# A two-layer trunk kernel: first stage reordered, gates by sigmoid in the last head, pooling widths paired, a fourth gate buffer

### What is the reference?

```
h = rms_norm(x, g0);  q, k, v, u, g = split(h @ w_in_even)      # x: (2048, 2048) f32 per core
a  = stick_breaking_attention(q, k, v)                          # 8 heads of 128: sigmoid, running product over keys
po = multiscale_pool(u)        # 4 groups of 256 channels, windows 2, 4, 8, 16, then a 256x256 linear and a scale
x1 = x + rms_norm((concat[a, po] * silu(g)) @ w_out_even, g1)
h  = rms_norm(x1, g2);  hc, bc, cc, ga, gb, g = split(h @ w_in_odd)
c_out = bc * conv3(cc * hc)
d  = silu(layer_norm(conv31(ga * sigmoid(gb)) + bias))
out = x1 + rms_norm((concat[c_out, d] * silu(g)) @ w_out_odd, g3)
```

### What does the change do?

First stage: seven x buffers instead of three (four of them in the part of R1 that is not yet written), the square and the normalization of tile n+1 issued ahead of the transposes of tile n, both evictions of a transpose on VectorE, and the gate units of block 0 issued one per tile. The norm's gain is loaded as one row and spread over the partitions by a matmul with ones. Loads of x and of pieces of the gate weights wait for one another. Last head: the 16 gate units use Sigmoid on ScalarE and a product on VectorE instead of Silu, and run in the last 36 of its 40 steps; the pooling weights and two of the four pooling projections are loaded there. Pooling: the passes take windows (16, 2) and (8, 4) instead of (2, 4) and (8, 16), and the last small product is issued inside the output phase's first tile. Second layer: each convolution unit is issued one GLU unit later; a fourth gate buffer is added; the LayerNorm's sums are formed after the first unit of the second gate block instead of after its last; the first short-convolution weights are loaded after the sixth gate block instead of before the second, and the second after the last LayerNorm product.

```diff
...
+        def tr_pe(xn, xnb, b0, b1):
+            for hf, bk in enumerate((b0, b1)):
+                pv = banks[bk].bitcast(BF16)
+                fns = [lambda q=q: T.transpose(pv[:, q * 128:(q + 1) * 128],
+                                               xn[:, (hf * 8 + q) * 128:(hf * 8 + q + 1) * 128], identb[:])
+                       for q in range(8)]
+                k.op(pe, fns, reads=[xnb, cb_], writes=[bankb[bk]])
+
+        def ev_dve(dst, i, dstb, b0, b1):
+            for hf, bk in enumerate((b0, b1)):
+                src = banks[bk].bitcast(BF16).rearrange("p (a b) -> p a b", a=8)
+                k.op(dve, lambda: V.tensor_copy(out=dst[:, hf * 8:hf * 8 + 8, i * 128:(i + 1) * 128], in_=src),
+                     reads=[bankb[bk]], writes=[dstb[i][hf]])
...
+        grow, growb = place("grow", [1, 2048], F32, 16384)
+        ones1, ones1b = place("ones1", [1, 128], F32, 78688)
...
+        for j in range(4):
+            xt.append((nc.alloc_sbuf_tensor_at("xq%d" % j, [128, 2048], F32, offset=R1o + 32768 + 8192 * j), Buf()))
+        for c in range(8, 16):
+            for tg in range(4):
+                yb[c][tg].old = [xt[3 + (c - 8) // 2][1]]
+        xc = [k.chan() for _ in range(7)]
...
-        def st_norm(n):
+            t, tb = xt[n % 7]
+            k.dma(sp, [(t[:], x_in[i * 128:(i + 1) * 128, :])], xc[n % 7], writes=[tb])
+
+        def st_sq(n):
             i = 15 - n
-            t, tb = xt[n % 3]
+            t, tb = xt[n % 7]
             xnt, xnb = xn[n % 2]
-            k.op(act, lambda: A.activation(out=xnt[:], in_=t[:], func=AF.Square, accum_out=stat[:, i:i + 1]),
-                 reads=[tb], writes=[xnb, ssb[i]])
+            k.op(act, lambda: A.activation(out=sqd[:], in_=t[:], func=AF.Square, accum_out=stat[:, i:i + 1]),
+                 reads=[tb], writes=[sqdb, ssb[i]])
             rstd_of(stat[:, i:i + 1], stat[:, 16 + i:17 + i], ssb[i])
+
+        def st_stt(n):
+            i = 15 - n
+            t, tb = xt[n % 7]
+            xnt, xnb = xn[n % 2]
             k.op(dve, lambda: V.scalar_tensor_tensor(out=xnt[:], in0=t[:], scalar=stat[:, 16 + i:17 + i], in1=gpre[:],
-                                                     op0=MUL, op1=MUL), reads=[tb, ssb[i], gpreb], writes=[xnb])
-            tr_evac(xnt, xnb, R0, i, h0b, (2 * n) % 4, (2 * n + 1) % 4)
-
-        for n in range(3):
+        st_load(0)
+        k.dma(sp, [(grow[:], gb_d[0][0:1, :])], gch, writes=[growb])
+        load_consts()
+        for n in range(1, 4):
             st_load(n)
+        k.op(pool, lambda: G.memset(ones1[:], 1.0), writes=[ones1b])
+        gpq = [gpreb.sub() for _ in range(4)]
+        for q in range(4):
+            k.op(pe, lambda: T.matmul(banks[4 + q], lhsT=ones1[:], rhs=grow[:, q * 512:(q + 1) * 512], start=True,
+                                      stop=True), reads=[growb, ones1b], writes=[bankb[4 + q]])
...
+        sqd, sqdb = place("sqd", [128, 2048], BF16, 73728)
         wg0, wg0b = wgs[0]
+        wg1, wg1b = wgs[1]
+        wpb1 = [wg1b.sub() for _ in range(4)]
+        wpc1 = [k.chan() for _ in range(4)]
+
+        def kview(src, p_):
+            return src[p_ * 4:p_ * 4 + 4].rearrange("dc p c -> p dc c")
+
         for p_ in range(4):
-            pool.wait(xt[min(p_, 2)][1].w)
-            k.dma(pool, [(wg0[:, p_ * 4:p_ * 4 + 4, :], w0g[0][p_ * 4:p_ * 4 + 4].rearrange("dc p c -> p dc c"))],
-                  wpc[p_], writes=[wpb[p_]])
+            pool.wait(xt[p_ // 2][1].w)
+            k.dma(pool, [(wg0[:, p_ * 4:p_ * 4 + 4, :], kview(w0g[0], p_))], wpc[p_], writes=[wpb[p_]])
+        for n in range(4, 7):
+            sp.wait(wpb[n - 3].w)
+            st_load(n)
+        k.dma(sp, [(fm[:], fm_d)], k.chan(), writes=[fmb])
+        pend = []
+
+        def g0_bank(cc, tg):
+            return 2 + ((3 - tg) * 4 + cc) % 6
+
+        def g0_act(tg):
+            for cc in range(4):
+                bk = g0_bank(cc, tg)
+                k.op(act, lambda: A.activation(out=y0(cc, tg * 512, (tg + 1) * 512), in_=banks[bk], func=AF.Silu),
+                     reads=[bankb[bk]], writes=[yb[cc][tg]])
+
+        def first_piece(p_):
+            for cc in range(4):
+                bk = g0_bank(cc, 3)
+                fns = [lambda dc=dc: T.matmul(banks[bk], lhsT=wg0[:, dc, cc * 128:(cc + 1) * 128],
+                                              rhs=R0[:, dc, 1536:2048], start=(dc == 0), stop=(dc == 15))
+                       for dc in range(p_ * 4, p_ * 4 + 4)]
+                k.op(pe, fns, reads=[wpb[p_]] + tgb(h0b, 3), writes=[bankb[bk]])
+            if p_ == 3:
+                g0_act(3)
+
+        def g0_unit(cc, tg):
+            proj(g0_bank(cc, tg), wg0, wg0b, cc * 128, R0, tgb(h0b, tg), tg * 512)
+            if cc == 3:
+                g0_act(tg)
+
+        st_sq(0)
+        st_stt(0)
         for n in range(16):
-            st_norm(n)
-            if n + 3 < 16:
-                st_load(n + 3)
-            if n == 4:
-                gate_load(1, wgs[1][0], wgs[1][1], wgc[1])
+            i = 15 - n
+            if n + 1 < 16:
+                st_sq(n + 1)
+                st_stt(n + 1)
+            tr_pe(xn[n % 2][0], xn[n % 2][1], 0, 1)
+            ev_dve(R0, i, h0b, 0, 1)
+            if n + 7 < 16:
+                st_load(n + 7)
+            if 4 <= n < 8:
+                pool.wait(xt[n % 7][1].w)
+                k.dma(pool, [(wg1[:, 4 * (n - 4):4 * (n - 4) + 4, :], kview(w0g[1], n - 4))], wpc1[n - 4],
+                      writes=[wpb1[n - 4]])
+            if pend:
+                pend.pop(0)()
             if n % 4 == 3:
                 tg = 3 - n // 4
                 if tg == 3:
-                    for p_ in range(4):
-                        for cc in range(4):
-                            bk = 4 + cc
-                            fns = [lambda dc=dc: T.matmul(banks[bk], lhsT=wg0[:, dc, cc * 128:(cc + 1) * 128],
-                                                          rhs=R0[:, dc, 1536:2048], start=(dc == 0), stop=(dc == 15))
-                                   for dc in range(p_ * 4, p_ * 4 + 4)]
-                            k.op(pe, fns, reads=[wpb[p_]] + tgb(h0b, 3), writes=[bankb[bk]])
-                            if p_ == 3:
-                                k.op(act, lambda: A.activation(out=y0(cc, 1536, 2048), in_=banks[bk], func=AF.Silu),
-                                     reads=[bankb[bk]], writes=[yb[cc][3]])
-                    for b_ in wpb:
-                        for s_, t_ in b_.r.items():
-                            wg0b.r[s_] = t_
+                    pend += [lambda p_=p_: first_piece(p_) for p_ in range(4)]
                 else:
-                    for cc in range(4):
-                        gate_unit(0, wg0, wg0b, cc, tg, 4 + cc)
+                    pend += [lambda cc=cc, tg=tg: g0_unit(cc, tg) for cc in range(4)]
+        for f in pend:
+            f()
         gate_load(2, wgs[0][0], wgs[0][1], wgc[0])
-        for cc in range(4):
-            for tg in (3, 2, 1, 0):
-                gate_unit(1, wgs[1][0], wgs[1][1], cc, tg, next_bank(4, 8))
+        for p_ in range(4):
+            for u, (tg, cc) in enumerate((t_, c_) for t_ in (3, 2) for c_ in range(4)):
+                bk = (2 + u) % 8
+                fns = [lambda dc=dc: T.matmul(banks[bk], lhsT=wg1[:, dc, cc * 128:(cc + 1) * 128],
+                                              rhs=R0[:, dc, tg * 512:(tg + 1) * 512], start=(dc == 0), stop=(dc == 15))
+                       for dc in range(p_ * 4, p_ * 4 + 4)]
+                k.op(pe, fns, reads=[wpb1[p_]] + tgb(h0b, tg), writes=[bankb[bk]])
+                if p_ == 3:
+                    k.op(act, lambda: A.activation(out=y0(4 + cc, tg * 512, (tg + 1) * 512), in_=banks[bk],
+                                                   func=AF.Silu), reads=[bankb[bk]], writes=[yb[4 + cc][tg]])
+        nb["n"] = 2
+        for tg in (1, 0):
+            for cc in range(4):
+                gate_unit(1, wg1, wg1b, cc, tg, next_bank(0, 8))
...
+                    g3sg = []
+
                     def g3_unit(cc, tg):
-                        gate_unit(3, g3["t"], g3["b"], cc, tg, pj_bank())
+                        if not g3sg:
+                            g3sg.extend(place("g3s", [128, 512], F32, 65600 + 2048 * j) for j in range(2))
+                        bk = pj_bank()
+                        c = 12 + cc
+                        sg, sgb = g3sg[tg % 2]
+                        proj(bk, g3["t"], g3["b"], cc * 128, R0, tgb(h0b, tg), tg * 512)
+                        k.op(act, lambda: A.activation(out=sg[:], in_=banks[bk], func=AF.Sigmoid),
+                             reads=[bankb[bk]], writes=[sgb])
+                        k.op(dve, lambda: V.tensor_tensor(out=y0(c, tg * 512, (tg + 1) * 512), in0=banks[bk],
+                                                          in1=sg[:], op=MUL),
+                             reads=[bankb[bk], sgb], writes=[yb[c][tg]])
 
```

(130 more changed lines are left out.)

### What does the profiler show before the change?

The page is one execution under the profiler, slowest core; times in us unless marked ns, Lnnn a source line. Parts: engine busy times, 40 slices in busy tenths (PEclk is TensorE's granted clock), DMA queues, the critical chain, the costliest instruction groups (busy, mean ns, idle before and its releaser), DMA issues.

```text
span 2425.7 us, 39685 instructions; the slowest of 8 cores (2416.0 to 2425.7 us)
## 1 busy us (share of the span) xinstructions
PE 2231.6 (92%) x13732; PEld 1178.2 (49%) x13732; DVE 1017.5 (42%) x1236; ACT 763.6 (31%) x1424; POOL 617.9 (25%) x612
## 2 busy tenths in 40 slices
PE   3449999999999977989999999999899999999997
PEld 2224456666677643434444455554344444444443
DVE  2320027877777633583444322223743232232222
ACT  3331115555555674113333222223300000002221
POOL 0000005555555532112333233341000000002333
PEclk9669999999999988999999999999999999999999
DMA  9214202222222023284444442346452222472434
GB/s 213 87 69 61 26 1 28 28 28 28 28 28 36 12 27 62 35 118 143 139 139 140 79 70 44 61 70 92 96 90 37 35 35 35 70 105 109 170 139 157
DMA packets 124305, 180.15 MB, mean 74 GB/s; under 512 B 22736, under 2 KB 104912, under 8 KB 113360
## 3 DMA queue, kind: packets, MB, share of 16 engines
q0 software_dynamic: 99296, 71.83, 22.4%
q1 hardware_dynamic: 24816, 105.78, 13.4%
HBM read 199.08 MB, written 33.55 MB: 96 GB/s over the span
## 4 chain that ended last, share of the span: by engine, by line
PE 82%; DVE 5%; DMA 4%; ACT 3%; issue 3%; POOL 1%; SPq 1%; DVEq 0%; ACTq 0%; POOLq 0%
PE ps L265 40%; PE ps L680 17%; PE ps L432 8%; PE ps L450 5%; PE ps L814 3%; PE ps L526 3%; PE ps L514 2%; PE ps L491 2%; DVE xn L339 2%; PE ps L278 1%; ACT xn L336 1%; DMA yp<-Rc 1%; DMA pw<-pw 1%; DMA xr<-x1s 1%; DVE PA L608 1%
## 5 line engine op out<-in xcount | busy, mean ns | idle before, releaser
L265 PE MATMUL ps<-R,w1s 128*128 128x512 bf16 x2048 | 442.2, 379 | 0.0
L506 POOL TENSOR_TENSOR At<-Cr 128x512 bf16<-128x512 f32 (+1 forms) x320 | 289.9, 911 | 383.0 <-DVE Cr L502 303.3
L265 PE MATMUL ps<-R,wg 128*128 128x512 bf16 x1472 | 332.7, 388 | 12.1 <-ACT gs L861 9.2
L265 PEld LDWEIGHTS ps<-R,w1s 128*128 128x128 bf16 x2048 | 200.4, 98 | 241.6
L432 PE MATMUL ps<-R,wh 128*128 128x512 bf16 x1024 | 252.0, 379 | 0.0
L700 POOL TENSOR_TENSOR xr<-xr,tmp 128x512 f32<-128x512 f32 x128 | 162.2, 1267 | 345.3 <-DVE tmp L697 172.4
L502 DVE TENSOR_TENSOR_SCAN Cr<-ps,Cr,zer 128x512 f32<-128x512 f32 (+1 forms) x192 | 207.8, 1082 | 86.2 <-ACT ps L497 65.6
L265 PEld LDWEIGHTS ps<-R,wg 128*128 128x128 bf16 x1472 | 145.6, 100 | 191.4 <-issue 29.4
L497 ACT ACTIVATE ps<-ps 128x512 f32<-128x512 f32 (+1 forms) x320 | 166.0, 519 | 199.6 <-PE ps L491 103.5
L265 PE MATMUL ps<-R,w1c 128*128 128x512 bf16 x1024 | 225.7, 379 | 1.9 <-DVE tmp L697 1.9
L502 DVE TENSOR_TENSOR_SCAN Cr<-ps,zer 128x512 f32<-128x512 f32 (+3 forms) x128 | 143.4, 1122 | 79.2 <-ACT ps L497 65.5
(11 more groups left out here) (115 smaller groups left out, 2427.3 us busy)
## 6 DMA issues: line engine op xcount, KB each, us to landing
xt<-x SPq DMA_DIRECT2D x16, 1024.0 KB, 6.4
xr<-x SPq DMA_DIRECT2D x16, 1024.0 KB, 7.8
x1s<-xr SPq DMA_DIRECT2D x16, 1024.0 KB, 5.5
w1s<-w1s POOLq DMA_DIRECT2D x8, 2048.0 KB, 17.1
xr<-x1s SPq DMA_DIRECT2D x16, 1024.0 KB, 7.0
out<-xr SPq DMA_DIRECT2D x16, 1024.0 KB, 4.8
wh<-w0h POOLq DMA_DIRECT2D x8, 1536.0 KB, 15.7
w1c<-w1c POOLq DMA_DIRECT2D x8, 1024.0 KB, 12.5
```

The source lines that it names most:

```text
L265: fns = [lambda dc=dc: T.matmul(banks[b][:, 0:n], lhsT=w[:, dc, c0:c0 + 128], rhs=rhs[:, dc, lo:lo + n], start=(dc == 0), stop=(dc == 15)) ...
L506: k.op(pool, lambda: G.tensor_tensor(out=a[:, 0:n], in0=C[:, 512 * c:512 * c + n], in1=C[:, 512 * c + 1:512 * c + 1 + n], op=SUB), reads=[ ...
```

### What were the times without the change?

| what | value |
|---|---|
| time, median of 3 runs | 2429.54 us |
| profiled execution: its own time / span of the slowest core | 2427.19 us / 2425.7 us |
| spans of the 8 cores | 2416.0 to 2425.7 us |
| TensorE busy | 2231.6 us, 92% |
| VectorE, ScalarE, GpSimd busy | 1017.5, 763.6, 617.9 us |
| TensorE on the chain that ended last | 82% |
| TensorE busy in 0 to 30, 30 to 60, 60 to 90, 90 to 120 us | 3.73, 19.75, 7.46, 17.61 us |
| TensorE busy in 120 to 150, 150 to 180, 180 to 210 us | 17.37, 9.40, 25.65 us |
| DMA share in 0 to 30, 30 to 60, 60 to 90 us | 0.91, 0.98, 0.36 |
| GpSimd's DMA queue (weights, cast to bf16): bytes, share of the span | 71.83 MB, 22.4% |
| SyncE's DMA queue (x and other f32 data): bytes, share of the span | 105.78 MB, 13.4% |

### Faster or slower?

The edit saved 5.4% of the run time.

The changed kernel takes 2296.87 us in its fastest run and 2297.70 us in the profiled one, against 2429.24 us (median) before: a ratio of 0.9459, 95% interval 0.9431 to 0.9486, or about 131 us less. The forecast was 2300 us, with a range of 2272 to 2332. Runs in which the cores of one die show a clearly lower granted clock take longer whatever the kernel and are left out (two of the changed kernel's four), and of the profiled run of the serial first stage only cores 4 to 7 are read for the same reason.

The account below looks back on a forecast made before the run. The prediction took the kernel, where the change acts, to be bound by TensorE waiting, not working. First stage 80, last head 18 and smaller waits 30 sum to 128 us off 2429.5: about 2300 us, range 2272 to 2332.

Parts of the forecast that it names:

- First stage, 80 us forecast: First stage: transposes wait 105.3 us for normalized tiles; overlapping engines leaves about 25 us of waiting, 80 us gained.
- Last head, 18 us forecast: Last head: Sigmoid for both removes table loads, 18.0 us each way; head becomes bound by TensorE, 18 of 36 us counted.
- Pooling, 17.7 us forecast: Pooling: waits go almost whole, 9.0 us for weights loaded during the last head, 8.7 us for VectorE in the wide pass.
- Gate buffer, 9.2 us forecast: Second layer: TensorE's 9.2 us wait for the gate buffer goes almost whole, with the sums ten microseconds earlier.
- the chain that sets the end: Whole kernel: the forecast claimed nothing added sits on this chain, so the summed gain of 128 us would hold.
- the first convolution's reload: First convolution: the 4.7 us wait for its reload goes almost whole, one of the smaller waits.
- the strongest way to end slower: Late first short-convolution weights and paced x loads starve TensorE; a 150 us stall gives about 2450 us; slower 0.01.

### Why was the prediction right, and where a step failed?

The main cause of the gain is the order of work in the first stage: 81.4 of about 131 us. With the old order put back alone, cores 4 to 7 took 2375 us (median) instead of 2292 and attention began at 315.6 us, about where it began before the change (312.0); with the old loads put back alone attention began at 231.5 us instead of 230.6, and the kernel took about 2303 us. So it is the overlap and not the buffers or the pacing.

*First stage, 80 us forecast, 81.4 measured.* The forecast said that about 25 of 105 us of waiting stay. TensorE waits 33.7 us in the stage now (20.8 for evictions, 7.0 for the row of gains, 5.9 for statistics) against 109.0 before: 75.3 us less. The remaining 6 us are clock, which the forecast did not count: TensorE's busy time there fell from 203.0 to 196.1 us at a granted clock of 0.85 and then 0.99, although 7.2 us for spreading the row of gains came on top. So the 80 us are right in mechanism, and their exactness is in part luck. With the gate units back in blocks, but normalization still a tile ahead, the kernel lost 46 us of the gain, so the place of the gate units is about half. The other half stays with normalizing a tile ahead and with the evictions on VectorE, which no run parted. The reason is in the order of ScalarE's queue: the Silu calls of a block stand before the square of the next tile but one, so one tile is ready when the block ends, and TensorE idles and loses clock. In that run a block ended at 94.1 us, the square began at 94.7, and the transposes that needed a free bank came at 101.8, behind that tile's normalization and an eviction on VectorE.

*Last head, 18 us forecast, 20.5 measured.* This is from the first attention projection to the first pooling projection; from the first to the last matmul of the attention projections, which end with the seventh head, it is 514 us in both kernels. With Silu put back alone the kernel took about 2318 us, and 31 table loads of 1.28 us were back. Of 39.7 us on ScalarE some 20 reach the end, since TensorE is the next limit: it is busy in 83.8 of the head's 97 us now.

*Pooling, 17.7 us forecast (9.0 for weights, 8.7 for VectorE), 24.4 measured.* The total was too small because only idle time was counted: TensorE's busy time in the stage fell from 131.0 to 123.3 us as its clock went from 0.94 to 1.00. For the 8.7 us the forecast gave two reasons, evenly paired window widths and the last small product moved into the output phase, and the first is worth little. With the old pairing put back alone TensorE waited 1.5 us for the products and the stage was 1.4 us longer. The longest single wait of before, 7.5 us, stood at the end of the last pass, just ahead of that last product, and the changed kernel puts work of the output projection before it. That fits the second reason, which was not tried by itself.

*Gate buffer, 9.2 us forecast, given back on the slowest core: the step that failed.* The forecast said that nothing added sits on the chain that sets the end. The fourth buffer does. It lies where the first short-convolution weights go, so their load can be issued only when VectorE has read it. The chain of waits of the changed kernel shows it:

```profile
1593.20 3.77 DVE Ry L1023
...
1597.52 20.34 DMA w1s<-w1s
1618.21 6.93 PE ps L267 x23
```

VectorE's product, then a 20.3 us load, then the first matmul that needs it: where TensorE had waited 9.2 us for the gate buffer, it now waits 11.8 us for the weights (on the other cores 6.4 to 8.8 us before, and 3.1 to 8.2 now). Its granted clock is 0.79 in 1600 to 1620 us and 0.95 in 1620 to 1640, and the short convolution behind takes 2.0 us longer than before. From the GLU's start to the short convolution's the forecast had 13.9 us, with 4.7 for the first convolution's reload; the slowest core gained 4.0 and the mean of the eight cores 6.2. With three buffers, an early load of the weights and the sums still early, the mean core gained 11.7 there and lost nothing in the short convolution. So the early sums did the work, and the fourth buffer, with the load that it delays, gave 5.5 us of it back before the short convolution and 2.2 in it. The forecast named this load, but as a stall of 150 us in the strongest way to end slower, and not as a term of the sum.

So the total came out at 128 against about 131 us partly by luck, with two errors of size that cancelled: about 10 us too much for the second layer, where the gate buffer stood, and about 10 too little for the clock and the heads.

### What carries over to other kernels?

Where a stage runs load, scalar, vector, matrix and eviction one after the other, look at every engine's queue, not at the loads: normalize a tile ahead and spread the matrix work so that no queue stands behind a block. When a buffer is added to remove a wait, look at what was to be loaded into that space next and whether it can still arrive in time. When idle time between matmuls goes away, count what the granted clock gives back as well. Before a small wait decides between two theories, read it on every core: 5.7 us on the slowest was at most 0.8 us on the other seven.

### What did the runs show of the hardware?

Matrix work interleaved with short pauses kept the granted clock at 0.94 in 60 to 120 us, while the same work in blocks of about 16 us with transposes between had 0.66 to 0.72. With three gate buffers the 2 MB load of the first short-convolution weights, issued at 1510 us and needed at 1612, was hidden entirely; in the changed kernel the same load, issued at 1597.5 us, took 20.3 us while the LayerNorm's small reloads shared the DMA engines, against a median of 16.1 for the eight loads of that kind. A row of gains spread by matmuls with ones replaced 1 MB of copies, but TensorE waited 7.0 us for it, and together with all other changes of the loads it moved the stage's end by 0.9 us.
